# Four expert matrices in one transfer of 8 MB, into a ring of eleven slots

## The edit

The three expert tensors are laid out anew in memory before the launch: four experts of a group are interleaved by partition, so that one partition's data for four matrices is one run of 64 KB. From them the loads take four matrices of a kind at once, into four neighbouring ring slots; where the ring ends between them, the transfer is split in two. Four sorts of loads stay single: the gate quarters of the first group, the down quarters of the last (both now read from tensors of their own, in runs of 16 KB instead of 4 KB), and `c` from 11 to 21 with 22 and 23. A transfer is issued once all the slots that it fills are free. In the first group `c` = 4 to 7 and `c` = 8 to 11 are loaded together (of these, only that of `c` = 4 in layer 0 is split, after its first matrix). A slot's semaphore now counts the transfers that begin in it. `w_ple` is loaded ahead of the first transfer whose first number is 11 or more, which is 12.

```diff
+        def expert_loads():
+            loads, c = [], 0
+            while c < NGRP * GCH:
+                quarters = c < GATE_CHUNKS or c >= NGRP * GCH - DOWN_CHUNKS
+                one = quarters or SLOTS <= c < 2 * SLOTS or c % TOGETHER
+                n = 1 if one else TOGETHER
+                loads.append((c, n))
+                c += n
+            return loads
...
+        def load_units(layer):
+            for c, n in expert_loads():
+                slot = (main[layer].turn + c) % SLOTS
+                fits = min(n, SLOTS - slot)
+                yield c, fits
+                if n > fits:
+                    yield c + fits, n - fits
...
         def landed_here(eng, position):
-            eng.wait_ge(landed[position % SLOTS], 16 * (position // SLOTS + 1))
+            slot, loads = LOAD_OF[position]
+            eng.wait_ge(landed[slot], 16 * loads)
...
                 if in_quarters(kind, place):
-                    each = rows_each // LANES
-                    src = w[layer, e0:e0 + LANES, :, :].rearrange("e (p r) f -> p e r f", r=rows_each)
-                    src, slot = src[:, :, j * each:(j + 1) * each, :], slot.rearrange("p (e r f) -> p e r f", e=LANES, r=each)
+                    src = (w_gate_first, None, w_down_last)[kind][layer, j, :, :]
+                    slot = ring[:, s, :]
+                elif n > 1:
+                    src = w[layer, quad0, :, j:j + n, :].rearrange("p e f -> p (e f)")
+                    slot = ring[:, s:s + n, :].rearrange("p n f -> p (n f)")
                 else:
-                    src = w[layer, bass.ds(e0 + j, 1), :, :].rearrange("e (p r) f -> p (e r f)", r=rows_each)
-                sp.dma_start(slot, src).then_inc(S.landed[(S.turn + c) % S.slots], 16)
+                    src = w[layer, bass.ds(quad0 + j // TOGETHER, 1), :, j % TOGETHER, :].rearrange("q p f -> p (q f)")
+                    slot = ring[:, s, :]
+                sp.dma_start(slot, src).then_inc(S.landed[s], 16)
...
-                for c in range(NGRP * GCH):
-                    if c == SLOTS:
+                units = list(load_units(layer))
+                behind_first = next(c for c, _ in units if c >= SLOTS)
+                for c, n in units:
+                    if c == behind_first:
                         sp.wait_ge(router_dot, TB * layer + TB)
                         sp.dma_start(ple_w, w_ple[layer].rearrange("(k p) n -> p k n", p=P)).then_inc(small_in, 16)
...
-                    slot_free(start + c)
-                    load_expert(S, layer, 0, c, FIRST if c < GCH else LAST if c >= (NGRP - 1) * GCH else MIDDLE)
+                    for i in range(n):
+                        slot_free(start + c + i)
+                    load_expert(S, layer, 0, c, FIRST if c < GCH else LAST if c >= (NGRP - 1) * GCH else MIDDLE, n)
```

More of the change, by code:

```diff
@@ L58 @@
 PAIR = 2 * GCH
+TOGETHER = 4
 assert PAIR % MORE_SLOTS == 0 and NGRP % 2 == 0
@@ L69, in trunk @@
 def trunk(nc, x, p, w_in_a, w_o_a, w_kv, w_q_b, w_o_b, w_router, b_router,
-          w_gate, w_up, w_down, w_ple, w_pg, ln_g, ln_b, ln_cols, out):
+          w_gate, w_up, w_down, w_gate_first, w_down_last, w_ple, w_pg, ln_g, ln_b, ln_cols, out):
     with ExitStack() as ctx:
@@ L242, in trunk @@
         ple_w = hT[:, :, :].rearrange("p k t -> p (k t)").rearrange("p (c n) -> p c n", c=PC)
+        def expert_loads():
[7 more added lines that the diff above has]
+            return loads
+        LOAD_OF, arrivals = {}, [0] * SLOTS
+        def load_units(layer):
[5 more added lines that the diff above has]
+                    yield c + fits, n - fits
+        position = 0
+        while position < len(STREAM):
+            kind, i = STREAM[position]
+            for c, n in [(0, 1)] if kind == "dense" else load_units(kind):
+                slot = position % SLOTS
+                arrivals[slot] += 1
+                for at_ in range(position, position + n):
+                    LOAD_OF[at_] = (slot, arrivals[slot])
+                position += n
         def dense_slot(j):
@@ L350, in load_dense, with load_expert @@
                 sp.dma_start(dense_slot(j), dense[j][0]).then_inc(landed[DENSE_AT[j] % SLOTS], 16)
-            def load_expert(S, layer, first_group, c, place=MIDDLE):
+            def load_expert(S, layer, first_group, c, place=MIDDLE, n=1):
                 kind, j = divmod(c % GCH, LANES)
                 w, rows_each = (w_gate, w_up, w_down)[kind], ROWS_OF[kind]
-                e0 = (first_group + c // GCH) * LANES
-                slot = ring[:, (S.turn + c) % S.slots, :]
+                quad0 = (first_group + c // GCH) * (LANES // TOGETHER)
+                s = (S.turn + c) % S.slots
                 if in_quarters(kind, place):
-                    each = rows_each // LANES
-                    src = w[layer, e0:e0 + LANES, :, :].rearrange("e (p r) f -> p e r f", r=rows_each)
-                    src, slot = src[:, :, j * each:(j + 1) * each, :], slot.rearrange("p (e r f) -> p e r f", e=LANES, r=each)
-                else:
-                    src = w[layer, bass.ds(e0 + j, 1), :, :].rearrange("e (p r) f -> p (e r f)", r=rows_each)
-                sp.dma_start(slot, src).then_inc(S.landed[(S.turn + c) % S.slots], 16)
+                    src = (w_gate_first, None, w_down_last)[kind][layer, j, :, :]
[3 more added lines that the diff above has]
+                    slot = ring[:, s:s + n, :].rearrange("p n f -> p (n f)")
+                else:
+                    src = w[layer, bass.ds(quad0 + j // TOGETHER, 1), :, j % TOGETHER, :].rearrange("q p f -> p (q f)")
+                    slot = ring[:, s, :]
+                sp.dma_start(slot, src).then_inc(S.landed[s], 16)
             def slot_free(position):
@@ L1387, in _ @@
                             turn(event + 2, 2, 1)
-INPUTS = ["x", "p", "w_in_a", "w_o_a", "w_kv_shared", "w_q_b", "w_o_b", "w_router", "b_router", "w_gate", "w_up", "w_down", "w_ple", "w_ple_gate", "ln_g", "ln_b", "ln_cols"]
+INPUTS = ["x", "p", "w_in_a", "w_o_a", "w_kv_shared", "w_q_b", "w_o_b", "w_router", "b_router", "w_gate", "w_up", "w_down", "w_gate_first", "w_down_last", "w_ple", "w_ple_gate", "ln_g", "ln_b", "ln_cols"]
 def kernel(**inputs):
@@ L1407 @@
     inputs["b_router"] = np.concatenate([inputs["b_router_group"], inputs["b_router_expert"]], axis=1)[None]
+    gate = inputs["w_gate"].reshape(DEPTH, NE, P, LANES, SLOT // LANES)[:, :LANES]
+    inputs["w_gate_first"] = gate.transpose(0, 3, 2, 1, 4).reshape(DEPTH, LANES, P, SLOT)
+    down = inputs["w_down"].reshape(DEPTH, NE, P, LANES, SLOT // LANES)[:, NE - LANES:]
+    inputs["w_down_last"] = down.transpose(0, 3, 2, 1, 4).reshape(DEPTH, LANES, P, SLOT)
+    for name in ("w_gate", "w_up", "w_down"):
+        w = inputs[name].reshape(DEPTH, NE // TOGETHER, TOGETHER, P, SLOT)
+        inputs[name] = w.transpose(0, 1, 3, 2, 4)
     arrays, args = {}, []
```

## The computation

```python
def expert_block(args):
    xb, e = args
    return (jax.nn.silu(xb @ w_gate[e]) * (xb @ w_up[e])) @ w_down[e]
```

## Baseline

| | before |
| --- | --- |
| time, median of 3 (lowest, highest) | 1158.76 us (1158.33, 1160.61) |
| time of the profiled execution, its span | 1159.76 us, 1157.6 us |
| PE, DVE, ACT busy | 909.7 us (79%), 271.8 us (23%), 181.5 us (16%) |
| moved by DMA | 439.32 MB, mean 380 GB/s |
| chain that ended last: DMA, PE, DVE | 51%, 44%, 3% |
| gate, up and down loads, issue to landing (median) | 31.8, 35.3, 35.9 us |

### Its profile

How to read it: one execution, slowest core, us unless ns; L and a number is a source line. 1 busy time by engine, 2 the same in 40 slices (tenths; PEclk the granted TensorE clock), 3 DMA queues, 4 the chain that set the end, 5 groups by cost and what they waited for, 6 DMA issues and landing times.

```text
span 1157.6 us, 11865 instructions
## 1 busy us (share of the span) xinstructions
PE 909.7 (79%) x5070; PEld 402.1 (35%) x5070; DVE 271.8 (23%) x706; ACT 181.5 (16%) x418; POOL 22.8 (2%) x34
## 2 busy tenths in 40 slices
PE   8999976676767676688999998686766676766996
PEld 6865331222122222132488553131312122211333
DVE  4744311001010101010734361010101010101056
ACT  2233210101010101010324241010101001100121
POOL 0001000000000000000200100000000000000011
PEclk9999998889798989789999999888888878887998
DMA  9984899999999999999994189999999999999951
GB/s 353 406 352 162 357 428 427 429 428 427 427 427 428 427 427 428 427 421 401 386 416 188 61 311 427 429 427 427 429 427 427 430 427 427 429 427 424 415 225 37
DMA packets 52076, 439.32 MB, mean 380 GB/s; under 512 B 3890, under 2 KB 5554, under 8 KB 29490
## 3 DMA queue, kind: packets, MB, share of 16 engines
q1 hardware_dynamic: 50514, 436.86, 90.8%
q10 hardware_dynamic: 1120, 1.57, 0.4%
q0 software_dynamic: 384, 0.05, 0.0%
HBM read 437.42 MB, written 1.05 MB: 379 GB/s over the span
## 4 chain that ended last, share of the span: by engine, by line
DMA 51%; PE 44%; DVE 3%; SPq 1%; issue 1%; ACT 0%; DVEq 0%
DMA ring<-in_w_down 18%; DMA ring<-in_w_gate 16%; DMA ring<-in_w_up 15%; PE bank L1282 13%; PE bank L1062 7%; PE bank L1070 6%; PE bank L1320 6%; PE bank L1181 5%; PE bank L1268 3%; PE bank L1155 1%; SPq L364 1%; PE bank L1172 1%; DMA ring<-in_w_in_a 1%; DVE acc L936 1%; PE bank L1218 1%
## 5 line engine op out<-in xcount | busy, mean ns | idle before, releaser
L1282 PE MATMUL bank<-ring,scratch 128*32 128x512 f32 x2048 | 305.3, 666 | 106.9 <-DMA ring<-in_w_up 67.1
L1320 PE MATMUL bank<-ring,scratch 128*32 128x512 f32 x1024 | 172.7, 715 | 80.5 <-DMA ring<-in_w_down 69.7
L1282 PEld LDWEIGHTS bank<-ring,scratch 128*32 128x32 f32 x2048 | 70.5, 119 | 299.2 <-issue 153.5
L1320 PEld LDWEIGHTS bank<-ring,scratch 128*32 128x32 f32 x1024 | 37.9, 127 | 203.2 <-DMA ring<-in_w_down 101.7
L936 DVE TENSOR_TENSOR acc<-acc,bank 128x512 f32<-128x512 f32 x60 | 39.5, 677 | 283.5 <-PE bank L1352 283.5
L1268 PE MATMUL bank<-scratch,h 128*128 128x128 f32 x512 | 71.6, 289 | 26.4 <-DVE acc L936 19.1
L1268 PEld LDWEIGHTS bank<-scratch,h 128*128 128x128 f32 x512 | 62.9, 197 | 61.1 <-issue 57.6
L1062 PE MATMUL bank<-hT,ring 128*128 128x256 f32 (+2 forms) x464 | 83.2, 336 | 0.9 <-DMA ring<-in_w_in_a 0.9
L553 ACT ACTIVATE scratch<-bank,cols_ln 128x128 f32<-128x128 f32 x128 | 51.7, 454 | 200.7 <-PE bank L1268 199.3
L1062 PEld LDWEIGHTS bank<-hT,ring 128*128 128x128 f32 (+1 forms) x464 | 72.6, 189 | 9.6 <-ACT hT L463 1.5
L1070 PE MATMUL bank<-ring,hT 128*128 128x512 f32 (+1 forms) x208 | 70.5, 495 | 0.4 <-ACT hT L472 0.4
(11 more groups left out here) (155 smaller groups left out, 538.8 us busy)
## 6 DMA issues: line engine op xcount, KB each, us to landing
ring<-in_w_gate SPq DMA_DIRECT2D x64, 2048.0 KB, 31.8
ring<-in_w_up SPq DMA_DIRECT2D x64, 2048.0 KB, 35.3
ring<-in_w_down SPq DMA_DIRECT2D x64, 2048.0 KB, 35.9
ring<-in_w_ple_gate SPq DMA_DIRECT2D x4, 2048.0 KB, 24.0
ring<-in_w_in_a SPq DMA_DIRECT2D x3, 2048.0 KB, 17.3
ring<-in_w_o_a SPq DMA_DIRECT2D x2, 2048.0 KB, 21.2
ring<-in_w_q_b SPq DMA_DIRECT2D x2, 2048.0 KB, 20.0
ring<-in_w_o_b SPq DMA_DIRECT2D x2, 2048.0 KB, 20.9
```

The lines of the kernel that those rows point to most:

```text
L1282: ins = mm(o[lane, :], xgT[:, k, lane], expert_row(S, first_slot, kind, quarters, e, k), start=(k == 0), stop=(k == GATE_ROWS - 1))
L1320: return mm(bank[4 + half_][lane, :], midT[:, k, lane], expert_row(S, c, DOWN, in_quarters(DOWN, place), e, k)[:, half_ * 512:(half_ + 1) ...
```

## Measured

The kernel now needs 3.7% more time.

| | before | after |
| --- | --- | --- |
| time, median | 1159.01 us | 1202.59 us (1201.07 to 1203.95) |
| ratio to before, 95% interval | | 1.0374 (1.0356 to 1.0392) |
| span of the profiled execution | 1157.6 us | 1201.8 us |
| PE busy | 909.7 us | 890.6 us |
| moved by DMA | 439.32 MB | 439.31 MB |

The change costs 43.6 us. The same bytes go over fewer packets, and PE is even busy for less time; what grew is waiting.

A forecast was written before the change was run, and what follows sets the result against it. The prediction took the expert stage to be bound by its loads, with the DMA engines at share 1.01 and 428 GB/s. Its terms summed as 1158.8 + 34.3 - 2 - 4 = 1187 us, range 1178 to 1195.

The forecast's parts named there:

- The loads held back at each layer's head: First group's down loads and w_ple: 7.34 MB per layer move from idle into saturated time, 34.3 us for two layers.
- There the larger transfer costs nothing: Expert stage: PE needs 13.8 us for four matrices, loading takes 19.6, so the next 8 MB can be requested in time.
- both layer ends follow their last load: End of each layer: it follows the last load, so 17.1 us of moved loads per layer count in full.
- The gain of larger pieces: Last down loads and quad loads: larger pieces give back 2 us and 4 us in all.
- 2 us for the last quarters: Last four down loads of a layer: 428 GB/s instead of 407 in 16 KB pieces, 1.0 us less per layer.
- 4 for the loads of four matrices: Quad loads, some 670 us: pieces of 64 KB could gain up to 1%, counted as 4 us, an estimate.
- The strongest way to the other side: Quad loads: rate up over 5%, to about 452 GB/s, saves 36 us, ends at about 1153 us; faster 0.04.

## Afterwards

### Why the prediction was right in its direction and wrong in its size

The kernel became 43.6 us slower, from 1159.0 to 1202.6 us; 1187 was forecast, at most 1195. Two causes made it slower, and one effect gave something back. The main cause is that loads which had used idle DMA time now wait for the last buffer of their transfer: it cost 34 us. Another 19 to 23 us, which the forecast put at nothing, came from a small load that the large pieces of weights held up.

**The loads held back at each layer's head: right.** The prediction said that the first group's four down loads, in one transfer, must wait for the last of their four ring slots, that the 1 MB load of `w_ple` falls behind them, and that 7.34 MB per layer so move from idle DMA time into saturated time, at 428 GB/s 34.3 us. The trace shows the transfer in layer 0 at 120.10 us instead of issues from 70.84, and a DMA share of 0.00 from 90 to 95 us and, within 0.01, over the whole of 80 to 120. With those four loads single again and nothing else undone the kernel took 1168.7 us, 33.9 less. Added to kernels that already eased the second cause, the same edit was worth 34.9 us (1190.65 to 1155.76, with `p` in fewer pieces) and 34.6 (1183.73 to 1149.13, with the last group's weights in smaller pieces).

**"There the larger transfer costs nothing", and "both layer ends follow their last load": this step failed.** The prediction looked at whether the next 8 MB could be asked for in time, and that held: the DMA share stayed at 1.00 in mid-layer. It did not ask who else uses the DMA engines. Near the end of each layer a small load of another queue, the embedding's input `p` with 256 KB in 256 pieces of 1 KB, has to get through, and TensorE needs it ahead of the embedding, up and down matmuls. It had taken 15.6 to 17.1 us and nobody waited; with weights in pieces of up to 64 KB it took 31.6 and 25.5 us, and TensorE stood 11.7 us in layer 0 and 5.8 in layer 1. Sixteen of the embedding's matmuls behind that wait took 9.8 us instead of 7.1 at a lower granted clock. In all the layers ended 13.8 and 8.8 us further behind their last load than before: 22.6 us that no term of the sum held. With the last group's gate and up weights in pieces of 16 KB, in transfers of the same size, `p` landed in 18.2 and 16.0 us and the kernel took 1183.7 us, 18.9 less than the changed one.

By the Trainium skill (DMA: Bandwidth & Descriptors, section Queues, rings and completion order), each DMA engine goes round the queues that have work and drains a packet of one before it turns to the next, typically some 9 to 17 descriptors. By that rule a queue with large packets holds up one with small ones in proportion to its packets' size. The direction agrees with the two runs that changed only piece sizes, of the weights (31.6 to 18.2 us in layer 0, 25.5 to 16.0 in layer 1) and of `p` (halving its number of pieces: 31.6 to 26.4 and 25.5 to 13.2). The count of a turn does not agree, and the measurement decides: the 256 pieces of `p` are 16 to each of the 16 DMA engines, if spread evenly, and an estimate from that count is one or two turns for them. The packet records of the traces show instead about one piece of weights for each piece of `p` (278 for 256 in layer 0 of the changed kernel, 118 of them of 64 KB at 2.42 us).

**The gain of larger pieces: right in kind, too small.** The prediction counted 2 us for the last quarters and 4 for the loads of four matrices. In the trace the last loads came 10.5 and 10.2 us later where 17.1 had been moved behind them: about 13.6 us of gain, with 430 GB/s from 120 to 480 us instead of 425. With the new layouts but single loads the kernel took 1155.9 us, 3.2 less than before; with both costs away and the large transfers kept, 1149.1, 10.0 less. That kernel had the last group's gate and up weights in pieces of 16 KB, which brought the last loads 1.8 and 1.4 us later and accounts for most of the difference to 13.6.

The sum by the trace is 34.3 us held back, 22.6 us for `p`, less 13.6 of faster loads: 43.3, where 43.6 were measured. The 13.6 are themselves what the 34.3 leave over the later landings, so this sum is no test of its own. The times of the kernels are one: each cost taken away alone gave 33.9 and 18.9 us, 52.8 in sum, and both together 53.5 (1202.6 to 1149.1). The 52.8 less the 10.0 of gain are 42.8 of the 43.6. The strongest way to the other side, a rate of 452 GB/s, did not come: 430 to 433. By the forecast's own terms it would have ended at about 1155 us, not 1153.

### What to carry to other kernels

Joining loads makes all of them wait for the last buffer any of them needs. Look at the places where the queue runs ahead of the work (there, the start of a stage), since bytes that were loaded in idle time and now aren't come back in a stage bound by loads: here 7.34 MB in each of two layers cost 34 us. Before making the pieces of a bulk load larger, list the small loads of other queues that meet it, and who waits for them; each may take longer while the bulk load's own rate shows nothing of it (`p` took 31.6 us instead of 17.1 in layer 0 while the bulk rate rose by 1%). Both costs could be avoided here by exceptions at the two ends of a layer, and the kernel was then 0.8% faster than at first, with 0.3 of that from the new layouts alone.

### What the runs showed of the hardware

- A load of 256 KB on a second queue took 15.6 to 17.1 us beside weights in pieces of 16 KB, and 25.5 to 31.6 us beside pieces of up to 64 KB, with the DMA engines at a mean share of 0.96 or more in both cases. In 128 pieces of 2 KB instead of 256 of 1 KB it took 13.2 and 26.4 us. Beside transfers of 8 MB in pieces of 16 KB it took 16.0 and 18.2 us, and beside loads of 2 MB in such pieces 15.3 and 17.3: the pieces set its time, and not the size of the transfers it meets. About one piece of weights moved for each piece of this load: 260 and 266 for 256 before the change, 278 and 244 after it.
- Pieces of 64 KB against 16 KB raised the rate of a saturated stretch only from 425 to 430 GB/s (120 to 480 us), 1.2%. One piece of 64 KB took 2.42 us, four of 16 KB 2.45.
- TensorE stood idle from 529.2 to 541.0 us. Its granted clock, where 1.00 is the level of 2.4 GHz and 0.50 that of 1.2 GHz, was 0.95 over 520 to 530 us, 0.73 over 530 to 540 and 0.59 over the next ten; the 16 embedding matmuls took 9.77 us there, and 7.11 us in the kernel before, where no wait stood ahead of them.
